# A ring of six weight slots used in pairs throughout, in a decoder layer on eight cores

### What is the reference?

```python
def reference(x, c, positions, w_ada, b_ada, w_in, w_gla_gate, b_gla_gate, gla_norm_g, w_out,
              ln1_g, ln1_b, w_up, conv_w, conv_b, w_down, ln2_g, ln2_b):
    for layer in range(DEPTH):                                   # DEPTH 1, D_MODEL 2048, SEQ 512
        mod = jax.nn.silu(c) @ w_ada[layer] + b_ada[layer]       # 2048 x 12288
        sh1, sc1, g1, sh2, sc2, g2 = [m[:, None, :] for m in jnp.split(mod, 6, axis=-1)]
        u = x * (1.0 + sc1) + sh1
        y = token_mixer(u, positions, w_in[layer], w_gla_gate[layer], b_gla_gate[layer],
                        gla_norm_g[layer], w_out[layer])         # linear and windowed attention
        x = layer_norm(DEEPNORM_ALPHA * x + (1.0 + g1) * y, ln1_g[layer], ln1_b[layer])
        u = x * (1.0 + sc2) + sh2
        y = conv_ffn(u, w_up[layer], conv_w[layer], conv_b[layer], w_down[layer])  # D_FF 5632
        x = layer_norm(DEEPNORM_ALPHA * x + (1.0 + g2) * y, ln2_g[layer], ln2_b[layer])
    return x
```

### Which lines change?

The ring has 6 slots, and 10 in the feed-forward stage, in fixed rotation. From the fifth block to the seventeenth from the end, blocks come two per transfer, into two neighbouring slots, once both of the slots' former blocks have been read; the other 21 come one by one. The two lent slots are gone. The split buffers are 3 instead of 4 (7 instead of 8 in the feed-forward stage), and up to that stage halves are split one at a time, up to two ahead of the matmuls, instead of two at a time. The weights lie in one array, `w_blocks`, in the order of the ring. The diff, cut to its core:

```diff
 SLOT = 2048
 PITCH = SLOT + 192
 HALF = SLOT // 2
-RING = 5
-MORE = 3
-W_RING = 4
+RING = 6
+MORE = 4
+W_RING = 3
 W_MORE = 4
 AHEAD = 6
 X_RING = 3
@@ -280,10 +280,10 @@
     base += [("warm", 0), ("out", 2), ("fold", 2), ("out", 3), ("stats", 0), ("fold", 3), ("stats", 1), ("final", 0)]
     plan, split = [], 0
     for step, i in base:
-        ahead = W_RING
+        upto = i + W_RING
         if step == "mm" and i >= FIRST_HALF["ua", 0]:
-            ahead = AHEAD if i < last_up + 5 else W_RING if i < end - 8 else 2
-        while step == "mm" and split < min((i + ahead) // 2 * 2, len(HALVES)):
+            upto = (i + (AHEAD if i < last_up + 5 else 4 if i < end - 8 else 2)) // 2 * 2
+        while step == "mm" and split < min(upto, len(HALVES)):
             plan.append(("prep", split))
             split += 1
         plan.append((step, i))
@@ -308,8 +308,8 @@
 RING_BLOCKS = [b for b in BLOCKS if b[0] != "x"]
 BLOCK_AT = {b: n for n, b in enumerate(RING_BLOCKS)}
 FFN_BLOCK = BLOCK_AT["w", FIRST_HALF["ua", 0] // 2]
-SINGLES = 16
-PAIR_FROM, PAIR_TO = FFN_BLOCK + RING + MORE, len(RING_BLOCKS) - SINGLES
+PAIR_FROM, PAIR_TO = 4, (len(RING_BLOCKS) - 16) // 2 * 2
+WIDER = (FFN_BLOCK + RING - 1) // RING * RING
 
 
 def paired(n):
@@ -319,42 +319,28 @@
 
 def pair_head(n):
 
-    return n - (n - PAIR_FROM) % 2 if paired(n) else n
-
-
-KEY_SLOT, VALUE_SLOT = RING + MORE, RING + MORE + 1
-X_SLOT_TILE = 3
-KEY_MARGIN = 11
-
-
-def worked_off(n):
+    return n - n % 2 if paired(n) else n
+
+
+def block_size(n):
 
     what, i = RING_BLOCKS[n]
-    return PLAN.index(("prep", 2 * i + 1) if what == "w" else ("ada", i))
-
-
-def extra_slot(n):
-
-    if BLOCK_AT["w", LAST_HALF["ka", AH - 1] // 2] + KEY_MARGIN < n and worked_off(n) < PLAN.index(("x_nat", X_SLOT_TILE)):
-        return KEY_SLOT
-    if BLOCK_AT["w", LAST_HALF["q", 4] // 2] + RING < n and worked_off(n) < PLAN.index(("grow_e", 0)):
-        return VALUE_SLOT
-    return None
+    return 2 * FIRST_W if what == "w" and i < KT // 2 else SLOT
+
+
+def place(n):
+
+    start = block_size(n - 1) if n % 2 else 0
+    return slice(start, start + block_size(n))
 
 
 def ring_slots():
 
-    slots, before, count, last, seen = [], [], [], {s: s - RING for s in range(RING)}, {}
+    slots, before, count, last, seen = [], [], [], {}, {}
     for n in range(len(RING_BLOCKS)):
-        if n < FFN_BLOCK:
-            extra = extra_slot(n)
-            s = min([*range(RING)] + [extra] * (extra is not None), key=lambda s: last.get(s, -RING))
-        else:
-            if n == FFN_BLOCK:
-                late = sorted(range(RING), key=last.get) + list(range(RING, RING + MORE))
-            s = late[(n - FFN_BLOCK) % (RING + MORE)]
+        s = n % RING if n < WIDER else (n - WIDER) % (RING + MORE)
         slots.append(s)
-        before.append(last[s] if last.get(s, -1) >= 0 else None)
+        before.append(last.get(s))
         head = slots[pair_head(n)]
         seen[head] = seen.get(head, 0) + (pair_head(n) == n)
         count.append(seen[head])
@@ -363,8 +349,6 @@
 
 
 SLOTS, BEFORE, SLOT_COUNT = ring_slots()
-LATE_ORDER = SLOTS[FFN_BLOCK:FFN_BLOCK + RING]
-LAST_IN = {s: n for n, s in enumerate(SLOTS)}
 
 
...
@@ -398,8 +382,7 @@
 
     ring_at = used[0]
     used[0] += RING * SLOT * 4
-    ring = [sb(f"ring{s}", [P, SLOT], F32, at=ring_at + LATE_ORDER.index(s) * SLOT * 4) for s in range(RING)]
-    csil = sb("csil", [P, D], F32)
+    ring = [sb(f"ring{s}", [P, SLOT], F32, at=ring_at + s * SLOT * 4) for s in range(RING)]
     wH = [sb(f"wH{s}", [P, HALF], F32R) for s in range(W_RING)]
     wL = [sb(f"wL{s}", [P, HALF], F32R) for s in range(W_RING)]
     vecs = sb("vecs", [P, NVEC], F32)
@@ -415,6 +398,8 @@
     gstat = sb("gstat", [Q, 2, GH], F32)
     astat = sb("astat", [Q, AH, 3], F32)
     lstat = sb("lstat", [P, 2, 8], F32)
+    csil_at = used[0]
+    csil = sb("csil", [P, D], F32)
     base = used[0]
 
     def over(name, shape, dt, kb):
...
@@ -513,32 +498,19 @@
     S = {n: nc.alloc_semaphore(n) for n in names}
     x_in = [nc.alloc_semaphore(f"x{s}_in") for s in range(X_RING)]
     late_in = [nc.alloc_semaphore(f"late{n}_in") for n in range(LATE)]
-    landed = [nc.alloc_semaphore(f"ring{s}_in") for s in range(RING + MORE + 2)]
+    landed = [nc.alloc_semaphore(f"ring{s}_in") for s in range(RING + MORE)]
     wH += [over(f"wHmore{s}", [P, HALF], F32R, kb) for s, kb in enumerate((128, 24, 56, 64))]
     wL += [over(f"wLmore{s}", [P, HALF], F32R, kb + 4) for s, kb in enumerate((128, 24, 56, 64))]
-    ring += [sb("more0", [P, SLOT], F32, at=ring_at + RING * SLOT * 4)]
-    ring += [over(f"more{s}", [P, SLOT], F32, 8 * s - 8) for s in range(1, MORE)]
-    ring += [over("key_slot", [P, SLOT], F32, 8 * X_SLOT_TILE), over("value_slot", [P, SLOT], F32, 128)]
-    duo = [sb(f"duo{s}", [P, 2 * SLOT], F32, at=ring_at + 2 * s * SLOT * 4) for s in range(3)]
-    duo += [over("duo3", [P, 2 * SLOT], F32, 0)]
+    ring += [sb(f"more{s}", [P, SLOT], F32, at=csil_at + s * SLOT * 4) for s in range(MORE)]
+    duo = [sb(f"duo{s}", [P, 2 * SLOT], F32, at=ring_at + 2 * s * SLOT * 4) for s in range(RING // 2)]
+    duo += [sb(f"duo{RING // 2 + s}", [P, 2 * SLOT], F32, at=csil_at + 2 * s * SLOT * 4) for s in range(MORE // 2)]
 
     def bank(b, rows=P, cols=T):
         return ps[0:rows, b, 0:cols]
 
-    def block_source(item):
-        what, i = item
-        if what == "ada":
-            return w_ada_t[i][:, 0:SLOT], SLOT
-        if i < KT // 2:
-            return w_first[i], 2 * FIRST_W
-        if paired(BLOCK_AT[item]):
-            return w_pairs[(BLOCK_AT[item] - PAIR_FROM) // 2][:, 0:2 * SLOT], 2 * SLOT
-        i -= KT // 2 + (PAIR_TO - PAIR_FROM if BLOCK_AT[item] >= PAIR_TO else 0)
-        return w_stream[i][:, 0:SLOT], SLOT
-
-    def duo_at(n):
-
-        return duo[(n - FFN_BLOCK) % (RING + MORE) // 2]
+    def raw_block(n):
+
+        return duo[SLOTS[n] // 2][:, place(n)] if paired(n) else ring[SLOTS[n]][:, 0:block_size(n)]
 
     def freed(item):
 
@@ -561,11 +533,7 @@
 
     def raw_half(h):
 
-        n = BLOCK_AT["w", h // 2]
-        slot = ring[SLOTS[n]]
-        if paired(n):
-            side = (n - PAIR_FROM) % 2 * SLOT
-            slot = duo_at(n)[:, side:side + SLOT]
+        slot = raw_block(BLOCK_AT["w", h // 2])
         size = FIRST_W if HALVES[h][0] == "first" else HALF
         return slot[:, h % 2 * size:(h % 2 + 1) * size], size
 
@@ -607,23 +575,20 @@
                 n = BLOCK_AT[item]
                 if pair_head(n) != n:
                     continue
-                last = n + 1 if paired(n) else n
-                if BEFORE[last] is not None:
-                    sp.wait_ge(*freed(RING_BLOCKS[BEFORE[last]]))
-                elif SLOTS[n] == RING:
-                    sp.wait_ge(S["ada_dot"], len(ADA_ORDER))
-                elif SLOTS[n] == KEY_SLOT:
-                    sp.wait_ge(S["w_used"], used_up("ka", AH - 1))
-                    sp.wait_ge(S["uw_ready"], 2)
-                elif SLOTS[n] == VALUE_SLOT:
-                    sp.wait_ge(S["w_used"], used_up("q", 4))
-                elif SLOTS[n] >= RING:
-                    sp.wait_ge(S["y_step"], 8)
-                source, size = block_source(item)
+                for m in (n, n + 1) if paired(n) else (n,):
+                    if BEFORE[m] is not None:
+                        sp.wait_ge(*freed(RING_BLOCKS[BEFORE[m]]))
+                    elif SLOTS[m] == RING:
+                        sp.wait_ge(S["ada_dot"], len(ADA_ORDER))
+                    elif SLOTS[m] > RING:
+                        sp.wait_ge(S["y_step"], 8)
+                source = w_blocks[n // 2][:, place(n)]
                 if paired(n):
-                    sp.dma_start(duo_at(n)[:], source).then_inc(landed[SLOTS[n]], 16)
+                    both = slice(0, place(n + 1).stop)
+                    sp.dma_start(duo[SLOTS[n] // 2][:, both], w_blocks[n // 2][:, both])\
+                        .then_inc(landed[SLOTS[n]], 16)
                 elif n < len(RING_BLOCKS) - LATE:
-                    sp.dma_start(ring[SLOTS[n]][:, 0:size], source).then_inc(landed[SLOTS[n]], 16)
+                    sp.dma_start(raw_block(n), source).then_inc(landed[SLOTS[n]], 16)
                 else:
 
                     second = late_in[n - len(RING_BLOCKS) + LATE]
...
-    start, end = len(w_stream) - len(RING_BLOCKS) + PAIR_FROM, len(w_stream) - SINGLES
-    w_pairs = np.zeros(((end - start) // 2, P, 2 * SLOT + PITCH - SLOT), f32)
-    w_pairs[:, :, 0:2 * SLOT] = w_stream[start:end].reshape(-1, 2, P, SLOT).transpose(0, 2, 1, 3)\
-        .reshape(-1, P, 2 * SLOT)
-    w_stream = spaced(np.concatenate([w_stream[:start], w_stream[end:]]))
-
-    w_ada_t = spaced(w_ada[0].T.reshape(6 * KT, P, D))
+    w_ada_t = w_ada[0].T.reshape(6 * KT, P, D)
+    w_blocks = np.zeros(((len(RING_BLOCKS) + 1) // 2, P, 2 * SLOT + PITCH - SLOT), f32)
+    for n, (what, i) in enumerate(RING_BLOCKS):
+        w_blocks[n // 2][:, place(n)] = \
```

(31 more changed lines are left out.)

### What does the profiler show before the change?

The page is one execution under the profiler, slowest core; times in us unless marked ns, Lnnn a source line. Parts: engine busy times, 40 slices in busy tenths (PEclk is TensorE's granted clock), DMA queues, the critical chain, the costliest instruction groups (busy, mean ns, idle before and its releaser), DMA issues.

```text
span 958.4 us, 10723 instructions; the slowest of 8 cores (951.1 to 958.4 us)
## 1 busy us (share of the span) xinstructions
PE 849.9 (89%) x3838; PEld 564.5 (59%) x3838; DVE 843.7 (88%) x1086; ACT 580.3 (61%) x843; POOL 11.4 (1%) x7
## 2 busy tenths in 40 slices
PE   4857889998998798989999799979997999889987
PEld 1645666786565377877875455545554555555553
DVE  5799898999899899988889799888989988888998
ACT  2311212644544555547677698797876777878884
POOL 0000000000000000000000000000004000000000
PEclk9977778789998999999999899989999999999999
DMA  9999999999999999999999999999999999999993
GB/s 268 346 334 330 335 340 339 336 343 338 338 340 342 335 338 346 338 333 328 327 337 343 343 307 333 340 344 341 341 345 344 332 334 346 351 331 343 344 331 132
DMA packets 39005, 317.09 MB, mean 331 GB/s; under 512 B 4421, under 2 KB 4743, under 8 KB 9380
## 3 DMA queue, kind: packets, MB, share of 16 engines
q1 hardware_dynamic: 37730, 311.31, 95.8%
q10 hardware_dynamic: 1223, 5.11, 1.6%
HBM read 315.62 MB, written 0.52 MB: 330 GB/s over the span
## 4 chain that ended last, share of the span: by engine, by line
DVE 38%; DMA 34%; PE 17%; ACT 6%; issue 4%; SPq 0%; ACTq 0%; DVEq 0%
DMA duo<-w_pairs 20%; PE ps L1261 17%; DVE wL L954 11%; DMA ring<-w_stream 10%; DVE ring L962 10%; DVE wLmore L954 7%; DMA ring<-w_ada_t 4%; ACT wH L676 3%; DVE tmp L1004 1%; DVE uL L1009 1%; ACT wHmore L676 1%; DVE yc L1238 1%; DVE yc L1244 1%; ACT u2f L897 1%; DVE zL L1140 0%
## 5 line engine op out<-in xcount | busy, mean ns | idle before, releaser
L962 DVE CUSTOM_DVE_ANT_0 ring<-ring,csil 128x2048 f32<-128x2048 f32 x91 | 206.7, 2284 | 15.4 <-ACT csil L667 9.2
L954 DVE TENSOR_TENSOR wL<-ring,wH 128x1024 fp32r<-128x1024 f32 (+1 forms) x138 | 160.5, 1205 | 34.4 <-ACT wH L676 34.0
L676 ACT ACTIVATE wH<-ring 128x1024 fp32r<-128x1024 f32 (+1 forms) x138 | 139.8, 1042 | 83.1 <-DMA ring<-w_stream 66.9
L954 DVE TENSOR_TENSOR wLmore<-duo,wHmore 128x1024 fp32r<-128x1024 f32 x108 | 130.5, 1260 | 23.1 <-ACT wHmore L676 22.9
L954 DVE TENSOR_TENSOR wL<-duo,wH 128x1024 fp32r<-128x1024 f32 x108 | 125.1, 1218 | 18.7 <-ACT wH L676 18.4
L1261 PE MATMUL ps<-uH,wH 128*128 128x512 f32 x208 | 93.6, 450 | 39.3 <-DVE uL L1009 24.6
L676 ACT ACTIVATE wHmore<-duo 128x1024 fp32r<-128x1024 f32 x108 | 106.8, 1052 | 32.0 <-DMA duo<-w_pairs 32.0
L676 ACT ACTIVATE wH<-duo 128x1024 fp32r<-128x1024 f32 x108 | 105.6, 1048 | 29.9 <-DMA duo<-w_pairs 29.7
L1261 PE MATMUL ps<-uH,wL 128*128 128x512 f32 x208 | 92.5, 445 | 0.0
L1261 PE MATMUL ps<-uL,wH 128*128 128x512 f32 x208 | 92.2, 444 | 0.0
L1261 PEld LDWEIGHTS ps<-uH,wH 128*128 128x128 f32 x208 | 44.8, 215 | 57.9 <-issue 30.9
(11 more groups left out here) (240 smaller groups left out, 1530.3 us busy)
## 6 DMA issues: line engine op xcount, KB each, us to landing
duo<-w_pairs SPq DMA_DIRECT2D x54, 2048.0 KB, 18.5
ring<-w_ada_t SPq DMA_DIRECT2D x91, 1024.0 KB, 12.6
ring<-w_stream SPq DMA_DIRECT2D x63, 1024.0 KB, 11.2
more<-w_stream SPq DMA_DIRECT2D x9, 1024.0 KB, 18.6
ring<-w_first SPq DMA_DIRECT2D x8, 912.0 KB, 11.8
xk<-x_t SPq DMA_DIRECT2D x16, 256.0 KB, 11.8
xn<-x_nat ACTq DMA_DIRECT2D x4, 1024.0 KB, 11.4
value_slot<-w_ada_t SPq DMA_DIRECT2D x4, 1024.0 KB, 13.5
```

The lines of the kernel that those rows point to most:

```text
L676: A_(split_half(i)[0][:, 0:size], raw, ACT.Copy).then_inc(S["w_hi"], 1)
L954: V.tensor_tensor(lo[:, 0:size], raw, hi[:, 0:size].bitcast(F32), ALU.subtract)\
L962: V.tensor_tensor_reduce(out=slot[:], in0=slot[:], in1=csil[:], scale=1.0, scalar=0.0, op0=ALU.mult, op1=ALU.add, accum_out=mod[:, i:i + 1])\
```

### What were the times without the change?

| what | value |
|---|---|
| time, median of 3 runs (lowest to highest) | 958.05 us (956.55 to 958.46) |
| the profiled execution's own time | 960.86 us |
| its span on the slowest core (all cores) | 958.4 us (951.1 to 958.4) |
| TensorE matmuls busy | 849.9 us, 89% |
| VectorE busy | 843.7 us, 88% |
| ScalarE busy | 580.3 us, 61% |
| bytes moved, mean rate | 317.09 MB, 331 GB/s |
| the queue of the weights, share of 16 DMA engines | 95.8% |

### What was expected?

The weight stream was taken to bound the kernel. From 958 us, gains of 4.7 us (2.8 rate, 1.9 layer norm) and losses of about 7 us at late readers gave 960.5 us, range 949 to 970.

### Faster or slower?

Run time went up by 6.4%.

The changed kernel takes 1019.79 us (median of 6 runs) against 958.25 us for the kernel before on the same chip: a ratio of 1.0644, 95% interval 1.0619 to 1.0669, so some 62 us slower. The ratio leaves out runs in which cores ran disturbed at a lower clock (one of the six, 1057.53 us). The profiled execution took 1017.74 us; its slowest core, core 3, has a span of 1015.1 us.

A forecast was written before the change was run, and what follows sets the result against it.

The forecast's parts named there:

- slower as the likeliest side: Whole kernel: slower by over 0.2% had chance 0.48, faster by over 0.2% 0.35, within 0.2% 0.17.
- What decides the time: Mixing and feed-forward stages: the weight stream bounds; bytes stay the same, time moves with rate and idle time of the queue.
- when a pair is given back: Ring of weights: a pair is freed after 2 x 2.28 us of reads, the next issued 7.7 us before its turn.
- a tie to TensorE: Split buffers: three of them tie ScalarE and VectorE closer to TensorE; no size of its own was given.
- The places of the loss: Where readers wait for TensorE, as in the z matmuls: two or three places at 2 to 3 us, about 7 us lost.
- The rate of pairs: Mixing stage, some 480 us under full load: 343 instead of 341 GB/s, 0.6%, a gain of 2.8 us.
- Ten slots over the layer norm: First layer norm: ten slots instead of eight carry the stream over it, 0.06 of 32 us, a gain of 1.9 us.
- The lent slots: Ring of weights: a lent slot adds 3.07 us of reserve; where one was lent, the reserve shrinks by 5 us.

### Why was the prediction wrong?

The prediction was 960.5 us with a range of 949 to 970, slower as the likeliest side. The side was right, the size was not: the change costs 62 us, not 2.5. The right side was in good part luck: the prediction set a small loss against a small gain, and the large loss was in neither.

**What decides the time.** That the weight stream bounds the kernel, and that time would move with idle time of its queue, held. The bytes are the same (317.09 MB), the rate of a full stretch is the same (339 to 344 GB/s in both kernels), and the queue's share of the span fell from 95.8% to 88.8%. From 48 to 264 us it fell from 1.00 to 0.82.

**The step that failed: when a pair is given back.** The prediction took a pair (two blocks in one transfer) as read in 2 x 2.28 us after it lands. The next would then be issued 13.9 us ahead of its landing and 7.7 us ahead of its turn, a reserve 2 to 5 us smaller than before. Issue to landing came out near that (median 14.4 us), and the read time is right for two ada blocks. It is wrong for a pair with a weight block in it, because the same change also splits the halves one at a time. In the first stage a whole step, with two more ada blocks, lies between the halves: their distance went from 1.0 to 9.9 us. The 8.9 us added are more than the 7.7 us of reserve that the prediction had worked out, so the queue runs dry, as between 124 and 132 us (share 0.37 and 0.00). The prediction mentioned the three split buffers, but took them for a tie to TensorE, and left the changed order of the splits out of the sum, at nothing.

**The main cause, shown from both sides.** The change costs 62 us chiefly because two of its parts meet: the halves of a weight block are split one at a time, and blocks come in pairs. The first delays the second half of each weight block, and thereby the slot; the pair keeps its neighbour's slot too; and SyncE issues in order, so the pair behind waits as well. In the kernel before, one-by-one splits alone, with all four split buffers, cost 3.8% (990.58 against 954.71 us). In the changed kernel, putting the two halves back together brought 6.4% down to 2.4%, and single transfers in the mixing stage brought it down to 1.8%. With both edits at once 1.7% stayed (ratio 1.0166). Against that version, in the ring of six, one-by-one splits with single transfers cost 0.1 points more, pairs with undivided splits 0.7, and the two together 4.8. The first two differences lie within the intervals.

**The places of the loss.** The prediction looked for late readers where TensorE is waited for, as around the z matmuls of the attention, and put about 7 us on two or three such places. In the profiled executions these matmuls take 147.9 us from the first to the last, 140.5 before, 7.4 us more: this loss was there, and about as large as counted. With single transfers they take 139.4 us, so it comes with the pairs, as predicted. But they begin at 382.3 us where it was 336.5: some 46 us of the 57 us between the two spans are lost ahead of them, where the prediction named no place. By the queue, (1 - 0.82) x 216, or 39 us, are idle from 48 to 264 us (share 1.00 before), and another 10 us ahead of 48 (2 before).

**The rate of pairs.** A gain of 2.8 us was counted on, since the feed-forward stage ran at 343 GB/s and mixing at 341. It was not there: with pairs and whole-block splits, a full stretch from 120 to 192 us ran at 338 GB/s with a share of 1.00, and the same stretch of the kernel before, with singles, at 338 as well. A difference of 0.6% between two stretches was no price for a transfer of twice the size.

**Ten slots over the layer norm.** The 1.9 us counted for them were the dip at the start of the feed-forward stage. Laid beside the same work it is gone: in the 12 us from that stage's first matmul on, the queue's share was 0.84 before (548 to 560 us) and is 1.01 in the changed kernel (613 to 625 us). In the 20 us ahead of that matmul it fell from 0.99 to 0.95, so about 1 us is left of the gain. From its first matmul to the end the stage takes 401.4 us, 410.4 before. That is not a gain of 9 us: two more slots can be filled before the stage begins, 2 x 3.07 or about 6 us of stream that is paid for earlier.

**The lent slots.** The prediction priced each at 3.07 us of reserve. Taking both away from the kernel before gave a ratio of 1.0000 (0.9966 to 1.0035).

**What stays open.** With single transfers and undivided splits 1.7% stay. Little of it lies ahead of the z matmuls, which begin at 338.0 us (336.5 before); they take 146.9 us instead of 140.5. With single transfers and one-by-one splits, where the first half of a block is split one step earlier, they take 139.4 us. So that part comes with the later first halves, under three split buffers; whether a fourth would take it away was not run. What the new layout of the ring and the third buffer do to the rest was not told apart, except that the third buffer cost nothing measurable under one-by-one splits.

### What carries over to other kernels?

A slot is taken until its last reader, and a transfer over two slots until the last reader of both; so list, for each slot, the place in the order of its last read, before a change to the order of the readers and a change to the size of the transfers go in together. A queue that shows a share of 1.00 tells nothing of how much reserve it has: set the reserve in us (issue to landing, less the block's own time) against the longest hold, not the mean one. In the ring of six with single transfers the reserve is 6 x 3.07 - 2.28 - 3.07, or 13.1 us (an estimate, from the time of a block and of its read in the kernel before). The mean hold over the first eight weight blocks was 8.8 us, the longest 13.9, and the share 0.95 and not 1.00. And larger transfers brought nothing to a queue that was never empty (338 GB/s with 1 MB and with 2 MB).

### What did the runs show of the hardware?

Transfers of 2 MB ran no faster than transfers of 1 MB in a full queue. With pairs and undivided splits the stretch from 120 to 192 us had a share of 1.00 and 338 GB/s; the kernel before, with single blocks, had the same two numbers there. As a whole the changed kernel moved the same 317.09 MB in 27,197 packets, the kernel before in 39,005.

A core can load faster for a few us than in its full stretches. Core 3 of the changed kernel had 432 GB/s from 120 to 124 us, and its queue was idle from 128 to 132 us. Core 2 in the same stretches (columns: us, then busy us and instructions of TensorE, weight loads, VectorE, ScalarE and GpSimd, then clock, share, GB/s; each core's time from its own start):

```profile
120.00:124.00 4.00, 4.00 (x18) 3.22 (x18) 2.83 (x5) 1.06 (x2) 0.00 (x0) 1.00 0.03 4
...
128.00:132.00 4.00, 3.32 (x10) 2.64 (x11) 3.74 (x6) 0.16 (x1) 0.00 (x0) 0.70 0.93 394
132.00:136.00 4.00, 4.00 (x16) 2.65 (x14) 1.90 (x2) 1.53 (x2) 0.00 (x0) 0.88 1.05 443
```

By these times core 2 was idle (0.03) when core 3 had its 432, and had 394 GB/s when core 3 was idle. How far apart the two cores started the trace does not show, so that one paused while the other was fast is likely and not shown. The Trainium skill's page HBM Reference says (Specifications (TRN2)) that two cores share one domain's bandwidth, about 358 GB/s each when both stream, and that one alone reaches about 425. The trace fits the figure for one core: the two fastest stretches have 432 and 443 GB/s at shares of 1.03 and 1.05, as a packet is counted whole where it starts, and 432 / 1.03 and 443 / 1.05 are 419 and 422 GB/s. The full stretches here ran at 337 to 344 GB/s, somewhat under the page's share.

Such fast stretches may soften idle time. In the stretches up to 648 us the change has 79 us of empty queue on core 3, summed as (1 - share) x length, against 5 us on core 7 before, and is only 57 us longer by the span. That the difference is a neighbour's pause was not tested.
